# Two token blocks of x are loaded back one attention pair earlier in an eight-core encoder layer

## The chip, the cores and the metric

One Trainium2 chip, eight cores. Every core runs the same program on its own data: one prompt stream of 2048 tokens and two sample streams of 64 tokens, 2176 tokens in all, and no core exchanges anything with another. The metric is the device time of the slowest core in microseconds (us).

## What is computed

One layer of a streaming encoder with width 1024: a gated feed-forward block, then attention and a short convolution in parallel, then a second gated feed-forward block. Each of the three adds to x. Cut to what matters here:

```python
h = modulate(rmsnorm(x, g_ffn1), sh1, sc1)
x = x + 0.5 * gt1 * swiglu(h, w_ffn1_in, w_ffn1_out)

h = modulate(rmsnorm(x, g_mix), sh2, sc2)
z = h @ w_in                                   # q, k, v, forget gate, conv inputs, merge gates
o_attn = fox_attention(q, k, v, logf, past_k, past_v, past_logf)     # 16 heads of 64
o_conv = B * short_conv(C * X)
m = sigmoid(ga) * o_attn + sigmoid(gc) * o_conv
x = x + gt2 * (m @ w_out)                      # <- reads the x of before the mixers

h = modulate(rmsnorm(x, g_ffn2), sh3, sc3)
x = x + 0.5 * gt3 * swiglu(h, w_ffn2_in, w_ffn2_out)
y = rmsnorm(x, g_final)
```

## The kernel before

**Tiling.** x is held transposed, channels over the 128 partitions. The 2176 tokens are cut into five blocks (`TBS`): tb 0 to 3 are the prompt, 512 tokens each, and tb 4 holds the 128 sample tokens. A block of x has 8 tiles of 128 channels. The SBUF tensor `RX` (68 KB in each partition) holds all of x in float32, block after block: tb 0 in its first 16 KB of each partition, tb 1 in the next 16 KB, and so on.

**RX has a second use.** While the mixers run, x is not needed, and `RX` holds their operands. At the end of the first feed-forward block `spill_x` (L828) stores each block of x to the DRAM tensor `xs`. Then the mixers write over it: the place of tb 0 takes q and v of the even pairs of heads (`B_q[0]`, `B_v[0]`) and a small tile of the forget gate (`B_flfs[1]`); the place of tb 1 takes k of the even pairs (`B_k[0]`) and the staging tiles from which k and v are stored (`B_stg`, three tiles); the place of tb 2 takes q and v of the odd pairs and the attention outputs `B_ob`; the places of tb 3 and tb 4 take k of the odd pairs and `B_ta`, the merge gate of attention.

**The attention stage** (L1405 to L1480) runs over the 8 pairs of heads, c = 0 to 7. A list of steps, `all_steps`, holds each pair's attention: for one block of keys TensorE multiplies k and q (S), ScalarE takes the exponential (E), and two steps later TensorE multiplies by v (V). Between the steps the loop places the pieces of a side queue, `side_list[c]`, so that they are spread over the pair: the merge gate (`ga_wrap`), the convolution (`conv_units`), and the projections of k, v and q for pair c + 1. Pair 7, the last, has only gate and convolution beside its attention: nothing is projected any more, no k or v is stored, and its q, k and v lie in the set of the odd pairs.

**The output projection** (`out_phase`, L697) comes next, with `order=MID`, which is tb 0, 1, 2, 4, 3. For each of 8 output tiles `mo` of a block, `out_mm` (L672) issues 8 matmuls into one of 4 PSUM banks in turn. `out_evict` (L680) then has VectorE compute x = bank * gate + x, in one instruction for a prompt tile and two of 64 columns for a sample tile (L683). It reads the old x, so it needs the block to be back in `RX`, and it frees the bank. ScalarE squares the new x (`n_sq`), and at the head of the next block `n_stats` sums the squares over channels with 8 matmuls by ones. The second feed-forward block follows.

**Coming back.** `reload_x` (L1484) loads one block from `xs` with one DMA on SP's queue. `alias_seed` makes it wait for the last reader and writer of what lay in its place. All five calls stand behind the last pair. Right after them `ring.done("kc")` frees two slots of weights, so that POOL's queue issues loads of the second feed-forward block's weights (`wsall<-w2i`).

**Queues.** SP's DMAs (`P.dma("sync", ...)`) are issued in program order by SyncE, which waits for the semaphores of each before issuing it. Weights are loaded on POOL's queue by `Ring`. Waits are worked out for each instruction from the buffers that it names (`_collect`).

Of the kernel before, what the change touches and what calls it, by code (L numbers as in the profile page):

```python
# [28 lines left out]
TBS = [(0, 512), (512, 512), (1024, 512), (1536, 512), (2048, 128)]  # L29
XOFF = [0, 4096, 8192, 12288, 16384]  # L30
# [215 lines left out]
def build_program():  # L246
# [31 lines left out]
    xs = nc.dram_tensor("xs", [128, XTOT], F32, kind="Internal").ap()  # L278
# [3 lines left out]
    with ExitStack() as ctx:  # L282
        P = Prog(nc, ctx)
        RX = P.sb("RX", [128, XTOT], F32)
# [91 lines left out]
        def alias_seed(bufs, srcs):  # L376
            toks = {}
            for sbuf in srcs:
                if sbuf.w is not None:
                    s_, v_ = sbuf.w  # L380
                    toks[s_] = max(toks.get(s_, 0), v_)
                for s_, v_ in sbuf.r.items():
                    toks[s_] = max(toks.get(s_, 0), v_)
            for b_ in bufs:
                for s_, v_ in toks.items():
                    b_.r[s_] = max(b_.r.get(s_, 0), v_)
# [129 lines left out]
        for hh in range(2):  # L516
# [3 lines left out]
                out=mask2[:, 128 + hh * 64:192 + hh * 64], in_=zer_bf[:, 0:64], pattern=[[1, 64]],  # L520
# [3 lines left out]
                out=mask2[:, 128 + hh * 64:192 + hh * 64], in_=mask2[:, 128 + hh * 64:192 + hh * 64],  # L524
# [301 lines left out]
        spill = [None] * 5  # L826
# [10 lines left out]
        B_q = [[[Buf() for _ in range(5)] for _ in range(2)] for _ in range(2)]  # L837
        B_qrow = [Buf() for _ in range(2)]
        B_k = [[[Buf() for _ in range(5)] for _ in range(2)] for _ in range(2)]
        B_krow = [Buf() for _ in range(2)]  # L840
        B_v = [[Buf() for _ in range(5)] for _ in range(2)]
        B_vone = [Buf() for _ in range(2)]
        B_qone = [Buf() for _ in range(2)]
        B_kone = [Buf() for _ in range(2)]
        B_stg = [Buf() for _ in range(3)]
# [3 lines left out]
        B_flfs = [Buf(), Buf()]  # L849
# [8 lines left out]
        xcol = lambda tb: [XB[k][tb] for k in range(8)]  # L858
        flat = lambda l_: [b for r_ in l_ for b in r_]
# [71 lines left out]
        def row_loads(c):  # L931
            st = c % 2
            P.dma("sync", lambda e: e.dma_start(out=q_aug[st][64:65, :, :], in_=fd[0:1, 2 * c:2 * c + 2, :]),
                  reads=B_fd + [B_qone[st]], writes=[B_qrow[st]])
            P.dma("sync", lambda e: e.dma_start(out=k_aug[st][65:68, :, :], in_=fd[:, 2 * c:2 * c + 2, :]),
                  reads=B_fd + [B_kone[st]], writes=[B_krow[st]])
# [20 lines left out]
        def tick():  # L957
            gs[0] += 1
            i = 0
            while i < len(due):  # L960
                if due[i][0] <= gs[0]:
                    due.pop(i)[1]()
                else:
                    i += 1
# [373 lines left out]
        def side_one():  # L1338
            tag, cost, fn = side_q.pop(0)
            fn()  # L1340
            return cost
# [60 lines left out]
        flush()  # L1402
        del P_BANKS[3:]

        LA = 2  # L1405
        all_steps = []
        for c in range(8):
# [30 lines left out]
        done_c = 0.0  # L1438
        for n in range(-LA, N):
            if n >= 0:  # L1440
                c = all_steps[n][0]
                if c != ncur:
                    while side_q:
                        tick()
                        side_one()
                    ncur = c
                    side_q.extend(side_list[c])
                    done_w = done_c = 0.0
            tick()
            m_ = n + LA  # L1450
            if m_ < N:
                c2, w2, S_, E_, V_ = all_steps[m_]
                if m_ == 0 or all_steps[m_ - 1][0] != c2:
                    if c2 > 0:
                        while side_q:
                            tick()
                            side_one()
                        flush_marks = True
                        tick()
                    if c2 < 7:  # L1460
                        pass
                if S_ is not None:
                    S_()
                    E_()
            if n < 0:
                continue
            c, w, S_, E_, V_ = all_steps[n]
            done_w += w
            target = csum[c] * min(1.0, done_w / (wsum[c] * 0.97))
            while side_q and done_c + side_q[0][1] * 0.5 <= target:  # L1470
                done_c += side_one()
            V_()
            if n == 4 + 0 or (n > 0 and all_steps[n - 1][0] != c):
                pass
            if c < 7 and (n == 6 or (n > 8 and all_steps[n - 6][0] != c and all_steps[n - 5][0] == c)):
                row_loads(c + 1)
# [4 lines left out]
        out_toks.append(P.dma("sync", lambda e: e.dma_start(out=cvo, in_=CVO[:, :]), reads=[B_cvo]))  # L1481


        def reload_x(tb, srcs):  # L1484
            n = TBS[tb][1]
            alias_seed(xcol(tb), srcs)
            sl_ = slice(XOFF[tb], XOFF[tb] + 8 * n)
            P.dma("sync", lambda e: e.dma_start(out=RX[:, sl_], in_=xs[:, sl_]), writes=xcol(tb),
                  waits=[spill[tb]])
        reload_x(0, flat(B_q[0]) + [B_qrow[0], B_qone[0]] + B_v[0] + [B_vone[0]])  # L1490
        reload_x(1, flat(B_k[0]) + [B_krow[0], B_kone[0]] + B_stg)
        reload_x(2, flat(B_q[1]) + [B_qrow[1], B_qone[1]] + B_v[1] + [B_vone[1]] + B_ob)
        reload_x(3, flat(B_k[1]) + [B_krow[1], B_kone[1]] + B_ta)
        reload_x(4, B_ta)
# [138 lines left out]
```

How the kernel before makes its waits and increments, by code:

```python
            def body(eng):  # L200
                for fn, keep, s in lists[ename]:
                    for sm, val in keep:
                        eng.wait_ge(sm.h, val)
                    if fn is None:
                        continue
                    ins = fn(eng)
                    if s is not None:
                        ins.then_inc(s.h, s.step)
```

## Time and profile before

| | us |
|---|---|
| three runs, median | 1982.29 |
| lowest and highest of them | 1958.72 and 2092.65 |
| the profiled execution, whole | 1960.46 |
| its slowest core (core 3), first to last instruction | 1958.9 |
| its shortest core (core 4) | 1936.3 |

All views below are of core 3 of the profiled execution unless another core is named. Times in them are microseconds from the start of the core's span; in a row the first number is the start of a group of instructions and the second how long it took. PE is TensorE's matmuls, PEld its weight loads, DVE VectorE, ACT ScalarE, POOL GpSimd, SP SyncE. A bracket at the end of a row gives how long the engine was idle before the group and what ended that idle time. All matmuls that go through the helper `mm` stand on its lines L458 and L460, and the activations of `act` on L470, so stages are told apart by tile names: `pb<-RG,wsall` with 512 columns after 1366 us is the output projection, because the merged activations lie in `RG`.

### The profile page before, as it was taken

The page shows a single profiled execution, that of the slowest core. Times are in us where ns is not written, and L with a number is a line of the kernel's source. Part 1 is how long each engine was busy: PE and PEld are TensorE (multiplying, and loading weights), DVE is VectorE, ACT ScalarE, POOL GpSimd, SP SyncE. Part 2 cuts the span into 40 slices and gives each one's busy share as a digit, 9 for nine tenths or more (in the row PEclk, how much of TensorE's full clock was granted, in tenths as well). Part 3 has the DMA queues.
Part 4 walks back from the last instruction along what each step waited for, and adds up shares of the span by engine and source line. Part 5 has one row for each costly group of instructions (what it writes and reads, how often), then busy time and mean ns, then how long its engine had stood idle before and what let it go on. Part 6 is the DMA issues. An engine that isn't in the chain of part 4 may idle for free.

```text
span 1958.9 us, 35558 instructions; the slowest of 8 cores (1936.3 to 1958.9 us)
## 1 busy us (share of the span) xinstructions
PE 1822.9 (93%) x13360; PEld 966.5 (49%) x13360; DVE 760.4 (39%) x1401; ACT 768.5 (39%) x1496; POOL 134.6 (7%) x221
## 2 busy tenths in 40 slices
PE   3798899999998499999999999999899999999997
PEld 1244445554444256556565656565344444544443
DVE  1233123222356155554554555544562123322245
ACT  2454100111255366566556565566572110011132
POOL 2012100110003300000000000000000000000000
PEclk9899899999999799999999999999999999999998
DMA  9601910886225232223231323211622210322112
GB/s 173 187 4 18 160 25 2 139 136 97 65 98 118 56 66 70 58 57 77 48 79 35 80 36 93 52 47 33 206 44 43 33 31 8 65 44 33 17 64 119
DMA packets 42262, 137.91 MB, mean 70 GB/s; under 512 B 5456, under 2 KB 7856, under 8 KB 38992
## 3 DMA queue, kind: packets, MB, share of 16 engines
q0 software_dynamic: 25328, 80.99, 25.5%
q1 hardware_dynamic: 16768, 54.65, 7.9%
q8 instruction: 111, 1.82, 0.4%
q14 instruction: 55, 0.45, 0.1%
HBM read 180.18 MB, written 36.22 MB: 110 GB/s over the span
## 4 chain that ended last, share of the span: by engine, by line
PE 84%; DMA 5%; DVE 4%; ACT 3%; issue 3%; POOL 1%; DVEq 0%; ACTq 0%; SPq 0%; POOLq 0%
PE pb L460 80%; PE pb L458 3%; DMA wsall<-w1i 2%; DVE tw L632 1%; DMA RX<-xs 1%; ACT H L470 1%; DMA fd<-RX 1%; ACT tw L470 1%; DVE RX L683 1%; PE pb L1242 1%; DMA kT<-RX 0%; ACT RG L470 0%; DVE RX L644 0%; ACT L470 0%; DVE RG L669 0%
## 5 line engine op out<-in xcount | busy, mean ns | idle before, releaser
L460 PE MATMUL pb<-H,wsall 128*128 128x512 bf16 (+1 forms) x5760 | 1166.2, 351 | 48.4 <-ACT H L470 24.3
L460 PEld LDWEIGHTS pb<-H,wsall 128*128 128x128 bf16 x5760 | 512.6, 98 | 554.7 <-issue 86.7
L470 ACT ACTIVATE tw<-pb 128x512 bf16<-128x512 f32 (+3 forms) x320 | 169.5, 532 | 677.1 <-PE pb L460 667.7
L470 ACT ACTIVATE RG<-pb 128x512 bf16<-128x512 f32 (+3 forms) x688 | 344.5, 532 | 183.5 <-PE pb L460 157.6
L460 PE MATMUL pb<-RG,wsall 128*128 128x512 bf16 (+1 forms) x2080 | 389.0, 349 | 9.0 <-DVE RX L683 8.7
L669 DVE TENSOR_TENSOR RG<-pb,tw 128x512 bf16<-128x512 f32 (+1 forms) x218 | 132.9, 611 | 503.5 <-PE pb L460 448.3
L460 PEld LDWEIGHTS pb<-RG,wsall 128*128 128x128 bf16 x2080 | 186.9, 98 | 208.7 <-issue 14.3
L460 PE MATMUL pb<-RX 68*128 68x512 bf16 (+3 forms) x640 | 215.3, 349 | 26.9 <-ACT RX L470 26.9
L458 PEld LDWEIGHTS pb<-RX,RG 128*128 128x128 bf16 x2176 | 139.2, 97 | 108.0 <-issue 6.9
L683 DVE SCALAR_TENSOR_TENSOR RX<-pb,DER,RX 128x512 f32<-128x512 f32 (+1 forms) x192 | 112.4, 594 | 187.5 <-PE pb L460 182.1
L458 PE MATMUL pb<-RX,RG 128*128 128x65 bf16 x2176 | 169.7, 193 | 3.1 <-ACT RG L470 2.6
L470 ACT ACTIVATE scr<-RX 128x512 bf16<-128x512 f32 (+1 forms) x160 | 86.2, 560 | 116.4 <-DVE RX L683 106.1
L470 ACT ACTIVATE RX<-pb 128x512 f32<-128x512 f32 (+3 forms) x130 | 69.0, 536 | 110.9 <-DVE RX L1054 58.5
L470 ACT ACTIVATE H<-tw,MOD 128x512 bf16<-128x512 f32 (+1 forms) x144 | 85.8, 597 | 62.5 <-DVE tw L632 56.4
L632 DVE SCALAR_TENSOR_TENSOR tw<-RX,DER,pb 128x512 f32<-128x512 f32 (+1 forms) x144 | 84.7, 588 | 22.7 <-ACT pb L470 9.2
L460 PEld LDWEIGHTS pb<-RX 68*128 68x128 bf16 x640 | 61.7, 97 | 32.0 <-issue 27.5
L460 PE MATMUL pb<-wsall,H 128*128 128x128 bf16 x1088 | 71.8, 219 | 0.8 <-ACT RX L470 0.8
L460 PEld LDWEIGHTS pb<-wsall,H 128*128 128x128 bf16 x1088 | 65.4, 98 | 8.2 <-issue 2.2
L1054 DVE CAST RX<-pb 64x512 bf16<-64x512 f32 (+1 forms) x80 | 48.5, 606 | 38.4 <-PE pb L460 31.3
L460 PE MATMUL pb<-scr,ones_bf 128*128 128x512 bf16 (+1 forms) x160 | 34.3, 359 | 26.9 <-ACT scr L470 26.8
L1074 DVE TENSOR_SCALAR RX<-pb 64x512 bf16<-64x512 f32 (+1 forms) x70 | 42.6, 608 | 38.7 <-PE pb L460 34.7
L1133 DVE SCALAR_TENSOR_TENSOR tw<-RG,CWH,tw 128x512 f32<-128x512 f32 (+1 forms) x80 | 53.8, 672 | 8.8
(97 smaller groups left out, 702.4 us busy)
## 6 DMA issues: line engine op xcount, KB each, us to landing
wsall<-w_in POOLq DMA_DIRECT2D x32, 512.0 KB, 6.5
wsall<-w_ada POOLq DMA_DIRECT2D x28, 512.0 KB, 13.5
wsall<-w1i POOLq DMA_DIRECT2D x22, 512.0 KB, 19.1
wsall<-w2i POOLq DMA_DIRECT2D x22, 512.0 KB, 8.2
RX<-xT SPq DMA_DIRECT2D x4, 2048.0 KB
xs<-RX SPq DMA_DIRECT2D x4, 2048.0 KB
kT<-RX SPq DMA_DIRECT2D x32, 256.0 KB
vo<-RX SPq DMA_DIRECT2D x32, 256.0 KB
```

Source lines behind the costliest of these rows:

```text
L458: ins = e.matmul(o, lhsT=l, rhs=r, start=st, stop=sp, skip_group_check=True)
L460: ins = e.matmul(o, lhsT=l, rhs=r, start=st, stop=sp)
L470: return P.op("scalar", lambda e: e.activation(out=out, in_=in_, func=func, **kw), reads=reads, writes=writes)
L632: vec(lambda e, lo=lo, ln_=ln_, seq_=seq_: e.scalar_tensor_tensor(out=TW[i][:, lo:lo + ln_], in0=x_[:, lo:lo + ln_], scalar=der_ap(a_idx, ...
L669: vec(lambda e: e.tensor_tensor(out=gv[:, jj, t0:t0 + n], in0=PB[bb][:, 0:n], in1=SAB[ia][:, 0:n], op=ALU.mult), [PBB[bb], B_sab[ia]], [GB ...
L683: vec(lambda e, lo=lo, ln_=ln_, seq_=seq_: e.scalar_tensor_tensor(out=x_[:, lo:lo + ln_], in0=PB[bank][:, lo:lo + ln_], scalar=gate_ap(mo, ...
L1054: vec(lambda e, hh=hh: e.tensor_copy(out=k_aug[st_][0:64, hh, t0:t0 + n], in_=PB[b][hh * 64:(hh + 1) * 64, 0:n]), [PBB[b]], [B_k[st_][hh][ ...
L1074: vec(lambda e, hh=hh: e.tensor_scalar(out=q_aug[st_][0:64, hh, t0:t0 + n], in0=PB[b][hh * 64:(hh + 1) * 64, 0:n], scalar1=0.125, scalar2= ...
L1133: vec(lambda e, j=j: e.scalar_tensor_tensor(out=cy[:, 0:w], in0=U[:, o + j:o + j + w], scalar=CWH[:, c * 3 + j:c * 3 + j + 1], in1=cy[:, 0 ...
L1242: ins = e.transpose(pv[:, j * 128:(j + 1) * 128], OB[x_][:, j, :], ident_bf[:])
```

## The change

The function `reload_x` moves ahead of the attention loop. A new function, `reload_early`, calls it for blocks 0 and 1. It is called once, when the loop comes to the first step of pair 7. Blocks 2, 3 and 4 are loaded back where all five were before. Block 0 now also waits for `B_flfs[1]`, the forget gate's tile in its place, which is not used after the projections ahead of the attention loop. No other instruction is added or removed: five loads stay five loads, of the same bytes, on the same queue.

```diff
+        def reload_x(tb, srcs):
+            n = TBS[tb][1]
+            alias_seed(xcol(tb), srcs)
+            sl_ = slice(XOFF[tb], XOFF[tb] + 8 * n)
+            P.dma("sync", lambda e: e.dma_start(out=RX[:, sl_], in_=xs[:, sl_]), writes=xcol(tb),
+                  waits=[spill[tb]])
+        def reload_early():
+            reload_x(0, flat(B_q[0]) + [B_qrow[0], B_qone[0], B_flfs[1]] + B_v[0] + [B_vone[0]])
+            reload_x(1, flat(B_k[0]) + [B_krow[0], B_kone[0]] + B_stg)
+
         LA = 2
...
                     ncur = c
+                    if c == 7:
+                        reload_early()
                     side_q.extend(side_list[c])
...
-        def reload_x(tb, srcs):
-            n = TBS[tb][1]
-            alias_seed(xcol(tb), srcs)
-            sl_ = slice(XOFF[tb], XOFF[tb] + 8 * n)
-            P.dma("sync", lambda e: e.dma_start(out=RX[:, sl_], in_=xs[:, sl_]), writes=xcol(tb),
-                  waits=[spill[tb]])
-        reload_x(0, flat(B_q[0]) + [B_qrow[0], B_qone[0]] + B_v[0] + [B_vone[0]])
-        reload_x(1, flat(B_k[0]) + [B_krow[0], B_kone[0]] + B_stg)
         reload_x(2, flat(B_q[1]) + [B_qrow[1], B_qone[1]] + B_v[1] + [B_vone[1]] + B_ob)
         reload_x(3, flat(B_k[1]) + [B_krow[1], B_kone[1]] + B_ta)
         reload_x(4, B_ta)
```

## Rows read from the trace of the kernel before

**Rows 1.** The page, busy time of the engines and the chain by line
```profile
PE 1822.9 (93%) x13360; PEld 966.5 (49%) x13360; DVE 760.4 (39%) x1401; ACT 768.5 (39%) x1496; POOL 134.6 (7%) x221
...
PE pb L460 80%; PE pb L458 3%; DMA wsall<-w1i 2%; DVE tw L632 1%; DMA RX<-xs 1%; ACT H L470 1%; DMA fd<-RX 1%; ACT tw L470 1%; DVE RX L683 1%; PE pb L1242 1%; DMA kT<-RX 0%; ACT RG L470 0%; DVE RX L644 0%; ACT L470 0%; DVE RG L669 0%
```

**Rows 2.** The chain that ended last, 1350 to 1550 us: start, duration, what
```profile
1364.79 17.35 DMA RX<-xs
...
1383.14 25.80 PE pb L460 x112
```

**Rows 3.** PE in order of time, output projection of blocks 0 and 1
```profile
1367.86 8.75 PE L460 MATMUL pb<-RG,wsall 128*128 128x512 bf16 x32
1383.14 10.10 PE L460 MATMUL pb<-RG,wsall 128*128 128x512 bf16 x40 [6.53 <-DVE RX L683]
1393.24 1.89 PE L460 MATMUL pb<-scr,ones_bf 128*128 128x512 bf16 x8
1394.97 13.98 PE L460 MATMUL pb<-RG,wsall 128*128 128x512 bf16 x64
```

**Rows 4.** SP, DVE: the last store, the reloads, first evictions of blocks 0, 1, 2
```profile
1288.55 0.34 SPq L1025 DMA_DIRECT2D vo<-RX  x1
...
1364.79 4.70 SPq L1488 DMA_DIRECT2D RX<-xs  x5
...
1382.24 2.73 DVE L683 SCALAR_TENSOR_TENSOR RX<-pb,MOD,RX 128x512 f32<-128x512 f32 x4 [12.85 <-DMA RX<-xs]
...
1396.96 0.75 DVE L683 SCALAR_TENSOR_TENSOR RX<-pb,MOD,RX 128x512 f32<-128x512 f32 x1 [2.79 <-PE pb L460]
...
1412.77 0.75 DVE L683 SCALAR_TENSOR_TENSOR RX<-pb,MOD,RX 128x512 f32<-128x512 f32 x1 [2.90 <-PE pb L460]
```

**Rows 5.** Stretches: us, busy of PE, PEld, DVE, ACT, POOL; PEclk; DMA share; GB/s
```profile
1290.00:1295.00 5.00, 5.00 (x39) 2.57 (x38) 2.94 (x5) 2.43 (x5) 0.00 (x0) 1.00 0.72 127
1300.00:1364.00 64.00, 62.45 (x614) 36.37 (x614) 27.82 (x55) 45.29 (x94) 0.69 (x1) 1.00 0.06 10
1366.00:1382.00 16.00, 9.20 (x37) 3.73 (x36) 2.44 (x6) 0.00 (x0) 1.29 (x3) 0.80 0.96 237
1382.00:1386.00 4.00, 2.86 (x8) 1.09 (x9) 2.73 (x4) 2.52 (x4) 0.00 (x0) 0.52 1.03 268
1386.00:1400.00 14.00, 14.00 (x66) 6.21 (x65) 6.51 (x9) 7.09 (x11) 0.00 (x0) 1.00 1.00 275
```

**Rows 6.** PE's last product with v of pair 6, and the size of a reload
```profile
1298.42 0.19 PE L458 MATMUL pb<-RX,RG 128*128 128x65 bf16 x1
...
RX<-xs SPq DMA_DIRECT2D x4, 2048.0 KB
```

**Rows 7.** SP's longest waits near the change, and POOL's issues behind pair 7
```profile
SPq L203 <- DVE CVO L1124: 75.4, 1, 75.4
...
1364.16 0.56 POOL L392 DMA_DIRECT2D wsall<-w2i  x1 [22.48 <-PE pb L460]
1365.68 1.61 POOL L392 DMA_DIRECT2D wsall<-w2i  x3 [0.96 <-PE pb L458]
```

**Rows 8.** Cores 0, 5 and 7 (twice), PE: the same groups of the output projection
```profile
1381.98 10.32 PE L460 MATMUL pb<-RG,wsall 128*128 128x512 bf16 x40 [5.89 <-DVE RX L683]
...
1374.90 10.78 PE L460 MATMUL pb<-RG,wsall 128*128 128x512 bf16 x40 [7.28 <-DVE RX L683]
...
1361.48 7.07 PE L460 MATMUL pb<-RG,wsall 128*128 128x512 bf16 x32
1371.94 8.79 PE L460 MATMUL pb<-RG,wsall 128*128 128x512 bf16 x40 [3.40 <-DVE RX L683]
```

**Rows 9.** What PE waited for, 1383 us to the end: total, times, longest
```profile
PE pb L460 <- DVE RX L683: 7.9, 3, 6.5
```

**Rows 10.** Spans of the cores
```profile
core 0: 1957.9 us, clock 0.980
...
core 3: 1958.9 us, clock 0.979
```

## The prediction

> **What bounds the kernel now.** I read the page first. TensorE is busy for 93% of the span and VectorE and ScalarE for 39% each, and the chain that ended last is TensorE's for most of its length; the reload of x has 1% of it by itself [rows 1]. So only a stretch in which TensorE stands still, or runs at the lower clock, can be won, and the reader should look for one that the reload makes. The chain in order of time shows it: in the whole of 1350 to 1550 us one transfer stands on it, `RX<-xs`, 17.35 us long, and behind it TensorE's work again [rows 2].
>
> TensorE's own order of time shows what that transfer costs, which is far less than its length. The output projection starts at 1367.86 and does not need x at first: 32 matmuls fill the four banks in 8.75 us, to 1376.61. Then TensorE is idle for 6.53 us, to 1383.14, and its releaser is VectorE's eviction [rows 3]. VectorE itself had been idle for 12.85 us, and it was waiting for the reload; when block 0 landed it did four evictions one after another, from 1382.24 [rows 4]. So the wait is: reload, then eviction, then the bank for the fifth tile.
>
> The windows show a second loss right behind the first. From 1382 to 1386 us the granted clock is 0.52, which is nearly all the lower level of 1.2 GHz, after the engine had stood idle for 6.53 us; from 1386 on it is 1.00, the level of 2.4 GHz [rows 5]. The 40 matmuls of that group took 10.10 us, while the next 64 of the same form took 13.98 us at full clock [rows 3].
>
> **What the change removes.** Block 0 is in place before it is asked for, so the idle time goes: 6.53 us. With it goes the reason for the slow start behind it. At 13.98 / 64 = 0.218 us for a matmul, the 40 would take 8.74 us and not 10.10: 1.36 us. Sum: 7.89 us on core 3.
>
> The first 32 matmuls I leave at 8.75 us. They too are partly at the lower clock (0.218 x 32 is 6.98), but the idle time ahead of them belongs to the end of pair 7, where the last attention output is normalised and transposed, and the change leaves that as it is. Without the pause the fifth tile's bank must be free at 1376.61: the first tile is complete after about a quarter of the 8.75 us plus the slow start, some 3 to 4 us in, and its eviction takes 0.75 [rows 4]. That is about 4 us to spare, so nothing in VectorE takes the reload's place. From 1386 on the before kernel runs exactly so, TensorE 14.00 of 14.00 us busy [rows 5].
>
> **What it adds: two reloads in pair 7.** Each moves 2048 KB [rows 6]. When can they start? They wait for the last readers of the even set. TensorE's last product with v of pair 6 is at 1298.42 [rows 6], and the last store out of the staging tiles was issued at 1288.55 [rows 4]. Both reloads are thus issued at about 1299. At 268 GB/s, the rate during the reloads of before, one takes 2.10 MB / 268 = 7.8 us; at the 17.35 us that block 0 took while it shared the engines, both take 34.7 us. So they are there between 1315 and 1334. The first eviction that needs one is at about 1371. The margin is 37 us at the worst, and block 0 is first.
>
> Who hides them? The stretch from 1300 to 1364 us carries 10 GB/s, a DMA share of 0.06, while TensorE is 62.45 of 64 us busy [rows 5]: the transfers lie beside TensorE's work, in a stretch with empty DMA engines. What would they cost if they got in its way? The nearest rows are stretches with much traffic and full TensorE work: 5.00 of 5.00 us busy with a DMA share of 0.72 (attention, as here), 14.00 of 14.00 with 1.00 (output projection), both at clock 1.00 [rows 5]. I take 0 us. The other end is a rival below.
>
> **What stands behind them on SP's queue.** SP waits at each DMA in order. In pair 7 it has nothing to issue: after 1288.55 it stands for 75.4 us until the last convolution output, which it stores, and then come the reloads [rows 4, 7]. Moving two DMAs, with all their waits, into that hole holds up nobody. POOL's queue is not passed.
>
> **What is late next.** Block 1 is also early, so the next in question is block 2. In the kernel before its first eviction is at 1412.77 and waits for TensorE, not for x [rows 4]; 7.9 us earlier that is 1404.9. SP issues its five reloads in 4.70 us from 1364.79. With two of them gone block 2 is the first and not the third behind the same four weight loads of POOL [rows 7]. Even issued at 1369.5 and with 17.35 us of flight it lands at 1386.9, 18 us ahead. Blocks 4 and 3 come later still. I cost this at nothing; if block 2 took the whole time, each us beyond 1404.9 would be one lost. Behind the projection, nothing else gives time back: all TensorE's waits for evictions from 1383 us to the end come to 7.9 us in three pieces, of which 6.5 is the one above, so what follows moves up whole [rows 9].
>
> **The sum.** The profiled execution took 1960.46 us with a span of 1958.9 on core 3, which is the slowest. Other cores win other amounts. Core 0 gets 5.89 + (10.32 - 8.74) = 7.5 us and comes to 1957.9 - 7.5 = 1950.4; core 3 comes to 1951.0 and remains the slowest [rows 8, 10]. So 1960.46 - 7.9 = 1952.6 us, 0.4% less. The profiled execution agrees with the lowest of the three runs, 1958.72; their median, 1982.29, is 21.8 higher, and nothing in the rows says why. I forecast for an execution like the profiled one.
>
> **A rule beside the clock term.** The rows show that the slow start differs between cores of one execution: the 40 matmuls took 8.79 us on core 7 behind 3.40 us of idle time, and 10.78 on core 5 behind 7.28; the first 32 took 7.07 on core 7 and 8.75 on core 3 [rows 3, 8]. So the term of 1.36 lies between 0.05 and 2.04, and the first group may come out 1.68 shorter. The Trainium skill (TensorE: Matmul & The Clock Gate, What's actually happening) says that the number of matmuls at the lower clock varies from run to run with how the gate happens to stand, and advises against fitting it. By it the sum would be 6.5 us plus a part that no trace can fix; by the rows it is 7.9. The cores' differences agree with it.
>
> **Rivals.**
> 1. *The reload does not come early, or not early enough.* Some wait, a semaphore of an old store or of pair 6, holds SP until near the end of pair 7. For it: SP's waits are in order. Against it: the last store was issued 10 us earlier. Time: 1960.5. Chance 0.06.
> 2. *Slower: the two transfers slow pair 7.* They are in flight for 15.6 to 34.7 us. It decides against the change once TensorE's work in that time is drawn out by more than 7.9 us, which is 23% of the long flight or 51% of the short one. At 50% over 34.7 us it costs 17 us, and the time is 1970. Against it stand the two busy stretches above. Chance 0.05.
> 3. *The clock decides otherwise.* The gap at the end of pair 7 falls differently, so that the first group is at full clock (1.7 us more gained) or the slow matmuls remain (only the idle time won, 6.5). Time: 1950.9 or 1953.9. Chance 0.12, both together.
> 4. *Block 2 becomes the late one.* It would need 35 us from its issue where block 0 took 17.35 with the same company. If half of the gain went this way the time is 1956.5. Chance 0.03.
>
> The forecast itself, 7 to 9 us less, has 0.74.
>
> **Range and chances.** The low end takes what the rows allow together: 1.7 for the first group, 1.4 for a stall like core 5's (9.3 and not 7.9), and 1.7 because the lowest run was that much under the profiled one: 1952.6 - 4.8, rounded down to 1946. The high end takes in rivals 1, 2 and 4, and a middle run as before: 1982.29 - 7.9 = 1974. The likeliest case alone spans 1948 to 1956. More than 2% (39 us), about what a measurement of this kernel can tell from no change, is beyond every case but one in which runs differ for other reasons: faster 0.03, within 2% 0.94, slower 0.03.
>
> **What the changed kernel's profile would show.** Two `RX<-xs` issues near 1299 and three near 1365; DMA traffic of some 260 GB/s in 1300 to 1320; pair 7 as long as before; the first eviction of the output projection near 1371, waiting for TensorE and not for a transfer; the group of 32 matmuls merged with the next without a pause, and the clock at 1.00 from about 1374 on; the sum of ones for block 0 about 25.4 - 7.9 = 17.5 us after the start of the projection. The prediction is wrong if pair 7 grows, if VectorE still waits for a transfer at the first eviction, if block 2 stops it, or if another core than 3 gained so little that it becomes the slowest.

## The result: 0.6% less time, and the profile after

The changed kernel takes 1949.87 us in the median of twenty runs, the kernel before 1958.72 us in the median of its twenty. The ratio is 0.9943, with a 95% interval from 0.9923 to 0.9964; of 1958.7 us that is 11.2 us less (7.1 to 15.1). Some executions of either kernel take longer at a lower granted clock on the cores of one die, up to 2261 us, and the ratio leaves them out, so it is not the quotient of the two medians, which is 0.9955 (8.9 us less). The forecast was 7.9 us less, a ratio of 0.996. The median of the three runs shown ahead of the prediction was high; over twenty runs the kernel before stands where its profiled execution stood.

The profile after is shown for its slowest core, core 7. The page first, with the chain by line; `DMA RX<-xs`, which had 1% of the chain in [rows 1], is not in this line any more.

```profile
span 1947.3 us, 35560 instructions; the slowest of 8 cores (1940.6 to 1947.3 us)
...
PE pb L460 81%; PE pb L458 3%; DMA wsall<-w1i 2%; DVE tw L632 1%; ACT H L470 1%; DMA fd<-RX 1%; ACT tw L470 1%; DVE RX L683 1%; PE pb L1242 1%; DMA kT<-RX 0%; ACT RG L470 0%; DVE RX L644 0%; ACT L470 0%; DVE RG L669 0%; DVE RX L1229 0%
```

SP's and TensorE's order of time, changed kernel, core 7. They answer to [rows 4] and [rows 3], which are of core 3.

```profile
1287.17 0.33 SPq L1025 DMA_DIRECT2D vo<-RX  x1
1297.31 0.90 SPq L1409 DMA_DIRECT2D RX<-xs  x2
1363.03 0.34 SPq L1493 DMA_DIRECT2D cvT<-CVO  x1
1366.49 1.61 SPq L1409 DMA_DIRECT2D RX<-xs  x3
...
1366.02 0.38 PE L1242 MATMUL pb<-ident_bf,RX 128*128 128x128 bf16 x4 [1.33 <-DVE RX L1229]
1366.47 15.70 PE L460 MATMUL pb<-RG,wsall 128*128 128x512 bf16 x72
1382.17 1.89 PE L460 MATMUL pb<-scr,ones_bf 128*128 128x512 bf16 x8
```

Two reloads go out 10.1 us after the last store of v, where all five went out 76.2 us after it. The 32 and the 40 matmuls of [rows 3], with 6.53 us of idle time between them, are one group of 72 without a pause. From the first matmul of the output projection to the sum of ones behind block 0 it was 25.38 us on core 3 and is 15.70 us here.

VectorE's order of time, changed kernel, core 7: the first evictions of blocks 0, 1 and 2. All of them wait for TensorE, none for a transfer, and blocks 1 and 2 do so by the same 2.79 and 2.9 us as in [rows 4]. Block 2 was not late.

```profile
1368.54 0.75 DVE L683 SCALAR_TENSOR_TENSOR RX<-pb,MOD,RX 128x512 f32<-128x512 f32 x1 [0.54 <-PE pb L460]
...
1385.89 0.75 DVE L683 SCALAR_TENSOR_TENSOR RX<-pb,MOD,RX 128x512 f32<-128x512 f32 x1 [2.79 <-PE pb L460]
...
1401.70 0.75 DVE L683 SCALAR_TENSOR_TENSOR RX<-pb,MOD,RX 128x512 f32<-128x512 f32 x1 [2.91 <-PE pb L460]
```

The windows of the changed kernel, core 7, answer to [rows 5]; after the length of the stretch come busy time of PE, PEld, DVE, ACT and POOL, then PEclk, DMA share and GB/s. The first four hold the two early reloads: (233 + 356 + 426 + 41) GB/s over 4 us each are 4.2 MB, over about 13 us, at up to 426 GB/s. The last two are the start of the projection, at clock 1.00 where [rows 5] had 0.80 and 0.52 on core 3. Core 7 of the kernel before had no slow start to lose (8.79 us for the 40 matmuls, [rows 8]); what the slow start does on other cores is told below the table.

```profile
1298.00:1302.00 4.00, 3.64 (x54) 2.67 (x52) 2.48 (x6) 2.64 (x8) 0.00 (x0) 1.00 0.68 233
1302.00:1306.00 4.00, 3.39 (x52) 2.38 (x51) 1.30 (x3) 2.32 (x6) 0.00 (x0) 1.00 0.96 356
1306.00:1310.00 4.00, 4.00 (x40) 2.33 (x37) 1.65 (x7) 3.06 (x8) 0.00 (x0) 1.00 1.00 426
1310.00:1314.00 4.00, 4.00 (x40) 2.35 (x39) 1.57 (x4) 2.59 (x6) 0.00 (x0) 1.00 0.10 41
...
1366.00:1370.00 4.00, 3.91 (x21) 1.90 (x22) 2.13 (x3) 0.61 (x1) 0.00 (x0) 1.00 1.06 184
1370.00:1374.00 4.00, 4.00 (x20) 1.78 (x19) 1.86 (x3) 1.27 (x3) 0.00 (x0) 1.00 1.01 243
```

The difference of the two spans, 1958.9 - 1947.3 = 11.6 us, falls into three parts. The projection starts at 1366.47 in place of 1367.86: 1.39 us, from work ahead of the last pair that the change does not touch. Block 0's projection is 25.38 - 15.70 = 9.68 us shorter. And from its sum of ones to the end it is 565.66 against 565.13: 0.53.

**One measure for all that follows.** The cores start the projection at times up to 18 us apart (before: 1350.03 to 1367.86 us), so spans compare poorly. But from the last store of v to the first matmul of the projection it is 79.3 to 79.5 us on every core of both kernels. So I read, on each core, the time from the last store of v to the sum of ones behind block 0, and call it the stretch. Each figure below is the lowest and the highest of the eight cores of one profiled execution.

| kernel | block 0 issued after the last store of v | the stretch | TensorE idle for the eviction |
|---|---|---|---|
| before | 76.2 us | 98.6 to 104.7 | 2.2 to 7.3 |
| changed | 10.1 | 95.0 to 96.7 | 0 |
| only block 0 early | 10.1 | 95.0 to 96.7 | 0 |
| only block 1 early | 76.2 | 97.7 to 104.5 | 0.8 to 7.5 |
| weight loads held back | 76.2 | 95.0 to 96.9 | 0 to 1.8 |
| both early, four times | 10.1 | 95.0 to 96.7 | 0 |
| called four steps before the end | 10.1 | 95.0 to 96.7 | 0 |
| the same, with a wait | 76.4 | 98.5 to 104.6 | 3.3 to 7.1 |
| store behind the reloads | 10.1 | 95.0 to 96.7 | 0 |
| pause filled | 76.2 | 101.1 to 103.2 | 0 to 2.0 |
| before, with two tiles ahead | 76.2 | 100.2 to 104.9 | 4.5 to 9.1 |
| changed, with two tiles ahead | 10.1 | 93.9 | 0 |

Where the early kernels show 95.0 or 96.7, the difference is a slow start of the first matmuls of the projection, on three of eight cores in the changed kernel (72 matmuls in 17.39 us in place of 15.70). On core 1 of it the projection starts at 1361.63, and the granted clock is 0.50 from 1363 to 1365 us.

### The profile page after: what moved, and what is told of

Its sections match the earlier page's. It is cut to its first block, busy times and chain, and to the rows that moved or that the text cites. A ratio compares the mean times of both kernels' runs of the same rounds, so it can differ in the third digit from the quotient of the medians.

```text
span 1947.3 us, 35560 instructions; the slowest of 8 cores (1940.6 to 1947.3 us)
## 1 busy us (share of the span) xinstructions
PE 1819.3 (93%) x13360; PEld 965.7 (50%) x13360; DVE 760.4 (39%) x1401; ACT 768.4 (39%) x1496; POOL 135.0 (7%) x221
## 4 chain that ended last, share of the span: by engine, by line
PE 85%; DVE 4%; DMA 4%; ACT 3%; issue 3%; POOL 1%; DVEq 0%; ACTq 0%; SPq 0%; POOLq 0%
PE pb L460 81%; PE pb L458 3%; DMA wsall<-w1i 2%; DVE tw L632 1%; ACT H L470 1%; DMA fd<-RX 1%; ACT tw L470 1%; DVE RX L683 1%; PE pb L1242 1%; DMA kT<-RX 0%; ACT RG L470 0%; DVE RX L644 0%; ACT L470 0%; DVE RG L669 0%; DVE RX L1229 0%
## 6 DMA issues: line engine op xcount, KB each, us to landing
wsall<-w2i POOLq DMA_DIRECT2D x22, 512.0 KB, 10.1
```

## Experiments: which block it is, and what the early traffic costs

**Only block 0 early** (e1_only0), a part of the change alone.

```diff
         def reload_early():
             reload_x(0, ...)
-            reload_x(1, ...)
...
+        reload_x(1, ...)
         reload_x(2, ...)
```

> Only block 0 is loaded back early; block 1 comes back behind pair 7, first on SP's queue. I read the time from the first matmul of the output projection to the sum of ones behind block 0, by core (before: 19.3 to 25.4 us; changed kernel: 15.5 to 17.4), and the first eviction of block 1. Theory A (block 0's landing is the whole loss): 15.5 to 17.4 on all cores as with both early. Block 1, issued at about the start of the projection and 13 to 17 us in flight while it shares the DMA engines with the weight loads, lands just as its first eviction is due, 17.5 us in, so VectorE waits for it for 0 to 1 us at most. Rival B (both blocks count): block 1 takes over the stall, several us of waiting for a transfer at block 1's first eviction and little of the gain left.

The stretch is 95.0 to 96.7 us and no eviction waits for a transfer. On core 5 the other four reloads go out at 1361.51, and block 1's first eviction, 19.4 us after the projection's start, again waits only for TensorE:

```profile
1295.26 0.33 SPq L1409 DMA_DIRECT2D RX<-xs  x1
1360.98 0.33 SPq L1492 DMA_DIRECT2D cvT<-CVO  x1
1361.51 4.54 SPq L1409 DMA_DIRECT2D RX<-xs  x4
...
1383.85 0.75 DVE L683 SCALAR_TENSOR_TENSOR RX<-pb,MOD,RX 128x512 f32<-128x512 f32 x1 [2.79 <-PE pb L460]
```

Block 0 is the whole gain. Block 1, once it is the first in line, lands in the time that block 0's projection takes.

**Only block 1 early** (e2_only1), the other part.

```diff
         def reload_early():
-            reload_x(0, ...)
             reload_x(1, ...)
...
+        reload_x(0, ...)
         reload_x(2, ...)
```

> Only block 1 is early; block 0 comes back behind pair 7, first on SP's queue as before. Theory A: nothing is gained; from the first matmul of the projection to block 0's sum of ones 19 to 25 us, VectorE waits 8.5 to 13 us for the transfer, TensorE 2 to 7. Rival (block 0 was slowed by block 1 behind it on the same queue): block 0 lands in clearly less than 12.5 us on all cores, and 19 us or less.

Nothing is gained on the late cores (stretch up to 104.5 us), and VectorE waits 12.09 us on core 7, as it did before (7.2 to 12.2 us over the cores). From issue to the first eviction block 0 needs 11.8 to 16.8 us. So block 1, behind it on the queue, accounts for 1 us at most. That is not the cost of all reloads behind block 0: block 2 now stands there in place of block 1, some 3 us later, and no run left block 0 alone on the queue at this point. On whether block 1 counts, the two runs give the same answer from both sides. VectorE's row on core 7:

```profile
1378.19 2.73 DVE L683 SCALAR_TENSOR_TENSOR RX<-pb,MOD,RX 128x512 f32<-128x512 f32 x4 [12.09 <-DMA RX<-xs]
```

**Four times the early traffic** (e4_four).

```diff
                     if c == 7:
-                        reload_early()
+                        for _ in range(4):
+                            reload_early()
```

> Blocks 0 and 1 are each loaded four times during pair 7, 16.8 MB in place of 4.2, so that the DMA engines are busy for some 52 us of the 79 from the last store of v to the first matmul of the projection. Theory A (the traffic costs the engines nothing): these 79.3 us stay (79.3 in both kernels, on the slowest core), exponentials stay at 599 ns and products of the attention at their durations, the projection goes without a pause. Rival C (the traffic slows pair 7 a little, hidden in noise with one dose): four times the dose shows four times the cost; each 1% on 52 us is 0.5 us.

The stretch is 95.0 to 96.7 us, with 79.3 to 79.5 us up to the projection. That is within 0.02 us what the changed kernel shows, with 16.8 MB in flight in place of 4.2. Windows of core 7: 338 and 332 GB/s over 40 us, the clock 1.00, TensorE as busy as before.

```profile
1300.00:1320.00 20.00, 19.19 (x188) 11.18 (x186) 9.68 (x23) 14.08 (x30) 0.00 (x0) 1.00 1.00 338
1320.00:1340.00 20.00, 19.38 (x177) 10.72 (x176) 6.66 (x13) 13.93 (x28) 0.69 (x1) 1.00 1.01 332
```

The exponentials take 599 ns in these 40 us, and 599 and 600 in stretches of before without and with traffic. The early reloads cost the engines nothing that can be read.

## Experiments: what made block 0 late

**Weight loads held back** (e3_hold). All reloads stay behind pair 7, but POOL's four loads of second feed-forward weights wait for block 0: while `hold` is set, `Ring.pump` stops at such a load (not shown in the diff), and each load waits for what is in `load_waits`, here the transfer of block 0.

```diff
+        ring.hold = True
         LA = 2
...
+        ring.hold = False
+        load_waits.append(x0_tok)
         alias_seed([WSB[0], WSB[1]], [B_kc, B_kcrow, B_kcone])
         ring.done("kc")
+        load_waits.clear()
```

> All five reloads stay behind pair 7. The four loads of second feed-forward weights that POOL issues at that point wait until block 0 has landed. In the changed kernel two blocks alone took 13 us, 6.5 us each, while block 0 took 12.5 to 17.4 us in company. Theory A2 (block 0 is late because POOL's weight loads take half of the DMA engines' time): block 0 lands 7 to 9 us after its issue, TensorE's idle time shrinks to 0 to 2 us, 15.5 to 19 us from the first matmul of the projection to the sum of ones, and the time is 5 to 8 us under before. Rival (the HBM or the other reloads on SP's own queue set the flight): it lands in 12 to 17 us as before and nothing is gained.

The first eviction comes 8.0 to 11.0 us after the issue of the reloads, where before it came 12.6 to 17.5 us after it. TensorE's idle time falls to between 0 and 1.8 us, and the stretch to 95.0 to 96.9. Core 2 of this kernel: VectorE's and POOL's rows, with the reload issued at 1362.73.

```profile
1373.40 2.73 DVE L688 SCALAR_TENSOR_TENSOR RX<-pb,MOD,RX 128x512 f32<-128x512 f32 x4 [6.07 <-DMA RX<-xs]
...
1373.85 2.16 POOL L397 DMA_DIRECT2D wsall<-w2i  x4 [34.22 <-DMA RX<-xs]
```

The whole time is 1950.84 us in the median beside 1958.65, 7.8 us less; the ratio, 0.997 (0.989 to 1.005), is too wide to say so alone, and the verdict rests on the stretch. So block 0 was late for two reasons together: issued at the last moment, and sharing the DMA engines with four weight loads that nobody needed for another 80 us ([rows 7] has their issue, TensorE's first matmul on them in the kernel before is at 1446.75). Removing either takes away the stall, the early issue wholly and the held loads nearly: VectorE still waits 3.4 to 6.4 us for the reload here, but the four banks cover that on six cores of eight. The Trainium skill (DMA: Bandwidth & Descriptors, Queues, rings and completion order) says that each DMA engine takes the queues that have work for it in turn, packet by packet. The rates agree with a division by halves: on core 3 of the kernel before, 2.1 MB in 17.35 us are 121 GB/s, of 237 to 268 GB/s that the engines moved in all [rows 5]. The order of the packets itself is in no view here.

**The call moved to four steps before the end of pair 7** (e5_late4), meant as a dose between the two kernels.

```diff
-                    if c == 7:
-                        reload_early()
...
+            if n == N - 4:
+                reload_early()
             c, w, S_, E_, V_ = all_steps[n]
```

> Blocks 0 and 1 are called back four steps before the end of pair 7 in place of its start, so SP issues them some 3 us before the first matmul of the output projection. With both early at the start of pair 7 two blocks took 13 us; here the first evictions come due 2 to 3 us into the projection. Theory A (only the landing of block 0 against the due time of the first evictions counts, TensorE has four banks of room): block 0 lands 7 to 14 us after its issue, VectorE waits 1 to 8 us for it, TensorE 0 to 3 us, and the time from the first matmul to block 0's sum of ones is 15.5 to 21 us: between the two kernels. Rival (an early place in the program is what counts, through the order of waits on SP): 15.5 us as with the early call.

The rival was right, and for a reason that I had not seen: the stretch is 95.0 to 96.7 us, and the reloads go out 10.1 us after the last store of v on every core, exactly as with the call at the start of the pair. SP does not know where in the program the call stands; it goes by its own list and by semaphores. In the kernel before, what stood ahead of the reloads on that list was one small store, `cvT<-CVO`, 24 KB. It needs the last convolution output, which is ready at the end of pair 7. The next run asks whether this store was all that held them.

**The store behind the reloads** (e9_store_last): the kernel before with one line moved.

```diff
-        out_toks.append(P.dma("sync", lambda e: e.dma_start(out=cvo, in_=CVO[:, :]), reads=[B_cvo]))
...
         reload_x(4, B_ta)
+        out_toks.append(P.dma("sync", lambda e: e.dma_start(out=cvo, in_=CVO[:, :]), reads=[B_cvo]))
```

> The kernel before with one line moved: the store of the convolution's last rows (cvT<-CVO), which stood ahead of the five reloads on SP's queue, now stands behind them. No reload is called earlier. The run with the call four steps before the end showed both reloads issued at the same moment as with the early call, so a new theory D: nothing but this store held blocks 0 and 1 back; SP waits for its semaphores in order, 75 us for the last convolution output. It expects both reloads issued 10.1 us after the last store of v, in flight beside pair 7, 95.0 to 96.7 us from that store to block 0's sum of ones, and a ratio to before like the changed kernel's, 0.994 to 0.996. The theory of the prediction as written (the place of the call in the program is what brings them forward) expects no change: issue 76 us after the last store of v, 98.6 to 104.7 us, ratio 1.000.

It was. SP's order of time and its waits on core 7 of this kernel (the waits: in total, times, longest):

```profile
1287.01 0.34 SPq L1025 DMA_DIRECT2D vo<-RX  x1
1297.14 70.84 SPq L1487 DMA_DIRECT2D RX<-xs  x5
1368.04 0.45 SPq L1494 DMA_DIRECT2D cvT<-CVO  x1
...
SPq L203 <- PE pb L1242: 68.2, 1, 68.2
SPq L203 <- PE pb L458: 9.7, 1, 9.7
```

The group of five is now spread over 70.84 us. SP waits 9.7 us for pair 6's last product with v, issues blocks 0 and 1, waits 68.2 us for the last transposes, which block 2's place needs, and issues the rest. The 75.4 us for `DVE CVO` of [rows 7] are gone. Time: 1948.99 us beside 1959.02, ratio 0.9943 (0.9918 to 0.9968), the same as the changed kernel's. The Trainium skill (DMA: Bandwidth & Descriptors, Anatomy of one DMA) says that a semaphore wait happens on the issuing sequencer ahead of the dispatch; the order of these rows agrees, with 68.2 us of waiting on SP between the issues of blocks 1 and 2.

**The call four steps before the end, held there by a wait** (e11_held4): the dose that e5_late4 was meant to be. In addition each reload waits for TensorE's latest instruction at its place.

```diff
-                  waits=[spill[tb]])
+                  waits=[spill[tb], (P.esem["tensor"], P.esem["tensor"].count)])
```

> Blocks 0 and 1 really issued late in pair 7: the reloads are called four steps before the end and wait for TensorE's work of that place as well, so SP issues them 3 to 5 us before the first matmul of the projection and ahead of the weight loads. Theory A (only the landing of block 0 against the due time of the first four evictions counts): landing 7 to 12 us after issue, VectorE waits 0 to 7 us, TensorE 0 to 3, and from the last store of v to block 0's sum of ones 95 to 100 us. Rival (a small lead brings nothing, since two blocks in flight share the engines with the weight loads): 100 us and more as before.

The dose was missed a second time. The reloads of blocks 0 and 1 go out 76.4 us after the last store of v on every core, 0.2 us later than in the kernel before: SP waited 76.0 us for TensorE (core 7), until 2.9 us ahead of the projection, and the first weight load had gone out 0.8 us earlier. SP's rows on core 4:

```profile
1269.57 0.33 SPq L1025 DMA_DIRECT2D vo<-RX  x1
1346.01 0.85 SPq L1409 DMA_DIRECT2D RX<-xs  x2
```

So the stretch is that of the kernel before, 98.5 to 104.6 us, and block 0 needs 12.4 to 16.1 us to the first eviction (on core 2 the first weight load goes out at 1360.05, the reload at 1360.87, and VectorE's first eviction comes at 1376.94 after a wait of 11.66 us). The numbers are the rival's, but no lead was given, so the run decides nothing between the two theories. It does show that the call in pair 7 gains nothing once something late holds the reloads: the moment of issue counts.

The lead that would be enough can only be estimated. In the kernel before, the first eviction came 14.38 us into the projection on core 3 and 9.57 on core 7, and TensorE stood still for 6.53 and 3.40 us of that; so it has to come within about 7.9 us where the first matmuls are slow and 6.2 where they are not. From issue to first eviction it took 12.6 to 17.5 us beside the weight loads. By these numbers the issue has to be some 5 to 11 us ahead of the projection, where it was 3.1. No run has a lead between 3.1 and 69 us.

## Experiments: the slow start, and the next gap

**The pause filled with work** (e6_fill, then e10_fill2): the kernel before with 28 extra matmuls between the fourth and fifth tile of block 0, into a bank that nobody reads. The diff is of the second form.

```diff
             for mo in range(8):
+                    if order is MID and nk == 8 and tb == 0 and mo == 4:
+                        db = 4 + (cnt["stat"] + 2) % 4
+                        mm([(PB[db][:, 0:512], ones_bf[:], H[:, 0, 0:512], True, True)] * 28,
+                           [B_const, HB[0][0]], [PBB[db]])
                     bank = out_mm(tb, mo, wt, nk, rhs, rb(tb))
```

> The kernel before, with 28 extra matmuls of 512 columns (6.1 us) between the fourth and the fifth tile of block 0, into a bank that nobody reads: TensorE works in place of standing idle while block 0 is on its way. It tells the clock term of the prediction by itself. Theory A (the slow 40 matmuls behind the pause are slow because the engine stood idle): the 40 matmuls take 8.7 us in place of 10.1 to 10.8 on cores whose pause is filled, the clock stays at 1.00 there, and the projection of block 0 takes 23 to 24 us where it took 25. Rival (they are slow for another reason, the DMA traffic at that time): they stay at 10 us and more, at a clock near 0.5 for its first 4 us. Where the pause was short (2 to 4 us) the extra work costs 2 to 4 us of its own.

In this first form the operand was `SQB[0]`, a square that waits for block 0 itself, so the extra work came behind the pause and filled nothing; the one execution took 1965.07 us. It was still of use. On seven of eight cores the slow start moved onto it (7.7 to 9.1 us for the 28 matmuls, 6.2 on core 0, which had none), and the 40 behind it took 8.80 us on all eight. Core 1 of this kernel, TensorE:

```profile
1379.61 9.06 PE L460 MATMUL pb<-scr,ones_bf 128*128 128x512 bf16 x28 [8.66 <-ACT scr L470]
1388.51 8.80 PE L460 MATMUL pb<-RG,wsall 128*128 128x512 bf16 x40
```

> The filled pause once more: 28 extra matmuls (6.1 us) between the fourth and fifth tile of block 0, all reloads behind pair 7; this time their operand is a block of H that is ready, where the first form read a square that itself waited for block 0 and so came behind the pause. Theory A (the slow start follows the idle time): where the wait for the transfer exceeds 6 us of work the 40 matmuls behind take 8.7 to 9.0 us in place of 10.1 to 10.8, and the late cores show 1 to 1.8 us less from the last store of v to block 0's sum of ones than before's 104.2 to 104.7. Rival (the traffic slows them): 10 us and more. On cores with an idle time of 2 to 4 us it costs 2 to 4 us.

With a ready operand the pause is filled. Core 1 of this kernel:

```profile
1368.25 8.75 PE L460 MATMUL pb<-RG,wsall 128*128 128x512 bf16 x32
1376.84 6.21 PE L460 MATMUL pb<-H,ones_bf 128*128 128x512 bf16 x28
1382.88 8.80 PE L460 MATMUL pb<-RG,wsall 128*128 128x512 bf16 x40
```

The 40 matmuls take 8.8 us on all eight cores, also on core 4, where 1.96 us of idle time remain; before they took 10.1 to 10.8 on seven cores and 8.79 on one. The longest stretch falls from 104.7 to 103.2 us, though the reload is as late as ever. The reloads and weight loads fly as before in both forms, so the slow start goes with the idle time and not with the traffic, and is worth 1.3 to 2.0 us. Idle time does not always bring it: core 7 of the kernel before stood still for 3.40 us and had none. This confirms the prediction's second term by itself.

**Two tiles of the projection ahead of the last transposes** (e8_head2_only on the kernel before, e7_head2 on the changed one). With the stall gone, TensorE's next idle time is the 1.33 us ahead of L1242. It can be filled with 16 matmuls that are ready.

```diff
+        for mo in range(2):
+            pre[(0, mo)] = out_mm(0, mo, wt_out, 8, lambda q, t0, n: mv[:, q, t0:t0 + n],
+                                  [t[1] for t in wo_t] + [MB[q][0] for q in range(8)])
         flush()
...
-                    bank = out_mm(tb, mo, wt, nk, rhs, rb(tb))
+                    bank = pre.pop((tb, mo)) if (tb, mo) in pre else out_mm(tb, mo, wt, nk, rhs, rb(tb))
```

> The kernel before with the same two tiles ahead of the transposes, and all reloads behind pair 7. Theory A (there the landing of block 0 is the bound, and starting the projection sooner only lengthens the wait for it): first eviction still 15 to 17 us after the first reload's issue on the late cores, TensorE's idle time 1.3 to 1.8 us longer, from the last store of v to block 0's sum of ones 100 to 104.7 us as before (98.6 to 104.7). Rival (the gap at the end of pair 7 is a loss of its own): 1.3 to 3 us less than before on every core.

As expected, nothing: 100.2 to 104.9 us, and TensorE's idle time grows to 4.5 to 9.1. While block 0 is late, starting sooner only makes the wait longer.

> The changed kernel with one thing more: TensorE does the first two tiles of the output projection ahead of the last transposes of attention in place of behind them, which hides the 1.33 us that it waits for the last normalised output. Read from the last store of v to block 0's sum of ones: 95.0 us (cores at full clock) to 96.7 (cores with a slow start) in the changed kernel. Theory A (with the reload gone from the path, this gap bounds, and it also makes the slow start): 93.4 to 93.8 on all cores, so 1.3 to 3 us less than the changed kernel, about 1947.5 in time. Rival (VectorE's gate and eviction work behind the last attention output sets the pace, or the lower clock comes anyway): 95 us and more.

The stretch is 93.9 us on all eight cores, with no slow start on any: 1.1 us less than the good cores of the changed kernel, 2.8 less than the others. The slowest core of the changed kernel's profiled execution is a good one, so 1.1 us is all that it could win, and part of that is given back at once. Core 6, TensorE:

```profile
1366.08 3.61 PE L460 MATMUL pb<-RG,wsall 128*128 128x512 bf16 x16 [0.43 <-issue]
1369.53 0.39 PE L1243 MATMUL pb<-ident_bf,RX 128*128 128x128 bf16 x4
1369.75 12.25 PE L460 MATMUL pb<-RG,wsall 128*128 128x512 bf16 x56
1382.00 1.89 PE L460 MATMUL pb<-scr,ones_bf 128*128 128x512 bf16 x8
1383.72 13.98 PE L460 MATMUL pb<-RG,wsall 128*128 128x512 bf16 x64
1398.16 1.89 PE L460 MATMUL pb<-scr,ones_bf 128*128 128x512 bf16 x8 [0.46 <-ACT scr L470]
```

VectorE does the last gate ahead of the first eviction, which now comes 5.35 us into the projection and not 2.07; the squares seem to run behind, and the second sum of ones waits 0.46 us for them, where in the changed kernel it followed the matmuls at once. 1.13 - 0.46 leaves 0.7. The medians say 1949.15 against 1949.87 us, 0.7 less; the ratios to the kernel before, 0.9953 (0.9939 to 0.9968) and 0.9943 (0.9923 to 0.9964), cannot tell the two apart. The time of 1947.5 that I expected was not reached.

## Why the prediction was right, and where it was not

- *The stall and its mechanism: right.* Reload, eviction, bank was the chain; with block 0 early TensorE's idle time is 0 on all cores, and without it (e2_only1) it is there again.
- *The first term, 6.53 us: right* for core 3; the other cores lost 2.2 to 7.3 us.
- *The second term, 1.36 us for the slow start behind the pause: right,* and shown apart by e10_fill2.
- *The first 32 matmuls left at 8.75 us: this is where the size was off.* On the slowest core after, core 7, they are at full clock. The group of 72 takes 15.70 us, where I counted 8.75 + 8.74 = 17.49. That is 1.8 us, and 9.68 in all in place of 7.89. On three cores after it came as I had counted (17.39 us), so this was the luck of the core. It is about the 1.7 us that the prediction set aside for it as rival 3. In e7_head2, where the gap ahead is filled, all eight are at full clock.
- *The two reloads cost nothing: right,* in a four-fold dose too. They were issued 10.1 us after the last store of v (10.4 was read from pair 6's end), and landed after 13 us, where I had given them 15.6 to 34.7.
- *Block 2 not late: right,* and with margin: in e1_only0 even block 1 behind pair 7 is in time.
- *SP's queue: the row was read, but the wrong thing was taken from it.* The prediction saw SP stand for 75.4 us for the last convolution output [rows 7] and called it a hole into which two DMAs can be moved. The row says more: that wait is the reason why the reloads of before went out so late. Blocks 0 and 1 could have gone at 1299 from where they stood, had the 24 KB store not been ahead of them. The number came out right because the change takes them past the store; that this is the part of the change that does it, the prediction did not see (e5_late4, e9_store_last), and for that its number owes something to luck.
- *Why block 0 took 17.35 us: not asked.* The prediction noted that it shared the engines and took the time as given. It was the second part of the cause: with the weight loads held back the reload may stay where it was (e3_hold).
- *Core 3 remains the slowest: wrong.* The cores' starts of the projection move by several us from one execution to the next, so which core is last is chance.
- *The time itself:* 1952.6 us was forecast and 1949.87 measured. Of the 2.7 us between them 1.7 come from the start of the sum, the profiled execution's 1960.46 where the median is 1958.72. The low end of the range, 1946, lies 1.8 us under what its terms give: 1952.6 - 4.8 is 1947.8.

**What stays open.** Why the cores come to the projection up to 18 us apart is decided ahead of pair 7, and no run here looked there. Nor was it tested why block 0, in the same company, takes 12.6 us on one core and 17.5 on another; the four cores with the latest starts were among the five slowest to get it. No run shows how long a lead is needed between 3.1 and 69 us. The interval of the measured gain, 7.1 to 15.1 us, holds both the 7.9 of the forecast and the 9.7 of the stretch; the difference of the medians, 8.9 us, lies between them.

## What to carry to other kernels

When a transfer is late, ask first when it was issued and what stood ahead of it on its queue, not where its call is in the program: a small store that needs late data holds every load behind it, and moving that store is as good as moving the loads. Then ask who flew with it: loads that are needed 80 us later can wait for one that is needed now. And read a stall at the last engine in the chain: 17.35 us of transfer on the critical chain were 6.53 us of idle TensorE and 1.36 us of slow start, since four banks of work were done in its shadow.

## What the runs showed of the hardware

- Reloads of 2 MB, two in a row with the DMA engines to themselves, took 13 us together, 6.5 us each (up to 426 GB/s); one took 17.35 us on core 3 beside four weight loads on POOL's queue, and 8.0 to 11.0 us to its first use with those loads held back.
- 332 to 338 GB/s of DMA into SBUF for 40 us left the time from the last store of v to the projection, 79.3 us of attention, as it was to 0.02 us, and the exponentials at 599 ns.
- SP issues its DMAs in the order of its list: a store of 24 KB with a late source held the reloads behind it until 76.2 us after the last store of v, and with the store behind them two went out at 10.1 us.
- TensorE's slow start followed idle time of 2.2 to 7.3 us on seven of eight cores of the kernel before (not on core 7, behind 3.40 us) and cost 1.3 to 2.0 us; after the shorter gap of 1.33 us at the end of pair 7 it came on some cores and not on others (72 matmuls in 15.70 or 17.39 us), and never once that gap was filled.
